# The sample tail of an encoder layer reordered around its router, and attention with the values stationary on TensorE

**Profiler page.** The page is one execution under the profiler, slowest core; times in us unless marked ns, Lnnn a source line. Parts: engine busy times, 40 slices in busy tenths (PEclk is TensorE's granted clock), DMA queues, the critical chain, the costliest instruction groups (busy, mean ns, idle before and its releaser), DMA issues.

```text
span 2381.6 us, 43487 instructions
## 1 busy us (share of the span) xinstructions
PE 2293.4 (96%) x17700; PEld 2137.3 (90%) x17700; DVE 1556.0 (65%) x2008; ACT 1348.9 (57%) x1930; POOL 442.7 (19%) x302
## 2 busy tenths in 40 slices
PE   7999999999999995799999999999999999999997
PEld 6887788788878894799999999999999999999997
DVE  5443332312134382688888888888888888888884
ACT  6024453423231242577777777777777777777773
POOL 1032211344430173001101111110110110110110
PEclk9999999999999997899999999999999999999998
DMA  8211110233353354689889889889988988988982
GB/s 209 51 38 27 35 31 13 64 100 106 84 172 134 124 152 168 235 295 326 297 299 317 301 301 319 297 298 299 322 293 299 318 301 301 320 296 301 296 300 75
DMA packets 398211, 506.87 MB, mean 213 GB/s; under 512 B 32659, under 2 KB 254506, under 8 KB 398033
## 3 DMA queue, kind: packets, MB, share of 16 engines
q1 hardware_dynamic: 390464, 478.91, 60.4%
q0 software_dynamic: 7568, 25.44, 4.7%
HBM read 478.94 MB, written 25.36 MB: 212 GB/s over the span
## 4 chain that ended last, share of the span: by engine, by line
PE 94%; DVE 2%; DMA 1%; POOL 1%; ACT 1%; issue 1%; SPq 0%; DVEq 0%; POOLq 0%
PE ps L2035 38%; PE ps L1698 25%; PE ps L2041 18%; PE ps L1932 4%; PE ps L1724 2%; PE ps L1846 1%; PE ps L1856 1%; PE ps L2026 1%; PE ps L2028 1%; PE ps L2074 1%; PE ps L2075 1%; DMA m_raw<-in_w_in 0%; POOL w_lo L569 0%; PE ps L1943 0%; DMA xg_s<-xn_dram,idx_gather 0%
## 5 line engine op out<-in xcount | busy, mean ns | idle before, releaser
L569 DVE TENSOR_TENSOR w_lo<-raw,w_hi 128x2048 bf16<-128x2048 f32 x380 | 862.2, 2285 | 118.2 <-ACT w_hi L1134 118.2
L1134 ACT ACTIVATE w_hi<-raw 128x2048 fp32r<-128x2048 f32 x384 | 725.3, 1906 | 0.0
L2035 PE MATMUL ps<-x_hl,w_hi 128*128 128x320 f32 x4096 | 664.8, 315 | 3.5 <-DVE x_hl L1612 3.5
L2035 PEld LDWEIGHTS ps<-x_hl,w_hi 128*128 128x128 f32 x4096 | 603.5, 189 | 3.8 <-issue 3.8
L2041 PE MATMUL ps<-x_b,w_lo 128*128 128x160 bf16 x4096 | 336.3, 233 | 0.0
L2035 PE MATMUL ps<-act_hl,w_hi 128*128 128x320 f32 x2048 | 319.8, 312 | 0.0
L2041 PEld LDWEIGHTS ps<-x_b,w_lo 128*128 128x128 bf16 x4096 | 296.6, 98 | 12.6 <-issue 0.2
L2035 PEld LDWEIGHTS ps<-act_hl,w_hi 128*128 128x128 f32 x2048 | 300.7, 188 | 0.0
L1153 ACT ACTIVATE lows<-ps 128x320 f32<-128x320 f32 x256 | 111.8, 437 | 196.7 <-PE ps L2041 196.6
L922 POOL DMA_INDIRECT y_out<-ye_p,idx_scatter x16 | 49.8, 3115 | 743.4 <-DVE ye_s L1621 743.4
L2041 PE MATMUL ps<-act_b,w_lo 128*128 128x160 bf16 x2048 | 162.9, 233 | 0.0
(11 more groups left out here) (247 smaller groups left out, 2722.5 us busy)
## 6 DMA issues: line engine op xcount, KB each, us to landing
raw<-in_w_g SPq DMA_DIRECT2D x64, 2048.0 KB, 8.3
raw<-in_w_u SPq DMA_DIRECT2D x64, 2048.0 KB, 10.8
raw<-in_w_d SPq DMA_DIRECT2D x64, 2048.0 KB, 10.2
m_raw<-in_w_in SPq DMA_DIRECT2D x48, 512.0 KB, 5.0
h_raw<-in_w_in SPq DMA_DIRECT2D x12, 512.0 KB, 4.1
m_w<-in_w_na SPq DMA_DIRECT2D x24, 256.0 KB, 2.7
m_w<-in_w_fo SPq DMA_DIRECT2D x24, 256.0 KB, 2.8
x_in<-in_x SPq DMA_DIRECT2D x10, 512.0 KB, 4.4
```

The source lines that it names most:

```text
L569: engine.tensor_tensor(unit(w_lo, v), raw_half(v), unit(w_hi, v).bitcast(F32), ALU.subtract)\
L1134: act.activation(unit(w_hi, w), raw_half(w), ACT.Copy).then_inc(hi_ready, 1)
L2035: pe.matmul(out, unit(w_hi, v)[:, k, cols], hl[:, k, :, :].rearrange("p a n -> p (a n)"), start=k == 0, stop=False)
```

**Starting point.**

| what | value |
|---|---|
| time, median of 3 runs (lowest to highest) | 2384.03 us (2383.4 to 2386.74) |
| the profiled execution: its time / its span | 2383.43 us / 2381.6 us |
| mean granted TensorE clock | 0.982 |
| busy share: TensorE, VectorE, ScalarE, GpSimd | 96%, 65%, 57%, 19% |
| TensorE matmuls busy in 900 to 920 / 920 to 940 / 940 to 960 / 960 to 980 us | 15.89 / 8.19 / 0.00 / 15.37 us |
| granted clock in the same four stretches | 0.95 / 0.50 / 0.50 / 0.68 |
| sample gather, from issue to landing, shortest / median / longest of 16 | 4.0 / 7.8 / 8.5 us |

**Computes.**

```python
q = rmsnorm(q.reshape(B, S, N_HEADS_NA, HEAD_DIM), q_norm_g)
k = rmsnorm(k.reshape(B, S, N_HEADS_NA, HEAD_DIM), k_norm_g)
o_na = neighborhood_attention(q, k, v, rpb) @ w_na_out   # softmax(q k' + bias) v over 8x16 neighbours
...
merged = jax.nn.sigmoid(ga) * o_na + jax.nn.sigmoid(gf) * o_f
x = x + merged @ w_out
h2 = rmsnorm(x, norm2_g).reshape(B * S, D)
x = x + expert_choice_ffn(h2, w_router, w_gate_e, w_up_e, w_down_e).reshape(B, S, D)
...
aff = jax.nn.softmax((h @ w_router).astype(jnp.float32), axis=-1)
gates, idx = lax.top_k(aff.T, cap)      # 16 experts; cap is 128 of the prompt, 32 of the sample
xe = h[idx]
ye = (jax.nn.silu(xe @ wg) * (xe @ wu)) @ wd             # for each expert
```

**Patch.** In attention the values (128 keys x 64 columns of a head) become the stationary operand and the transposed probabilities the moving one, so that the product comes out turned already, the two heads of a pair in the two halves of the partitions. The transposes back and the division of the result are gone; instead VectorE multiplies the probabilities (128 x 256 or 128 x 384) with the reciprocal of the row sum before they are transposed.

In the tail, the output product of the last tile is made by column halves, with the transposes and the router of tile 8 between them. The last two tiles are turned before they are scaled, and their logits are scaled instead. The prompt rows of expert 0 are gathered as soon as the gates' last product is done, turned and split ahead of the sample's; the sample's rows are gathered as soon as their list stands. ScalarE makes two of the first four high parts before the last tiles' norms, and VectorE, not GpSimd, makes the four remainders. The loads of raw weights wait for less or for other things.

```diff
@@ -719,17 +724,19 @@
                 next_branches(q)
             sp.wait_ge(m_branch, 6 * KT)
             expert_load(0, 0)
-            for t in range(PT_TILES, NT):
-                store_x1(t)
-                store_xn(t)
+            store_x1(PT_TILES)
+            store_xn(PT_TILES)
+            store_x1(NT - 1)
             sp.wait_ge(o_mm, NT)
-            for c in range(1, RAW_SLOTS - 1):
-                expert_load(0, c)
+            expert_load(0, 1)
+            store_xn(NT - 1)
+            expert_load(0, 2)
             for u in range(2):
                 sp.wait_ge(x1_stored[u], 16 * (NT // 2))
                 sp.wait_ge(xn_stored[u], 16 * (NT // 2))
             sp.wait_ge(o_tr, NT)
             sp.wait_ge(o_log, NT)
+            sp.wait_ge(gathered, 32)
             expert_load(0, RAW_SLOTS - 1)
 
             def wait_chunk_split(e, c):
@@ -739,9 +746,10 @@
                         wait_split(sp, e, v)
                         apart(sp, sp_passed)
...
@@ -879,17 +887,27 @@
                     pool.affine_select(out=anti[:, :], in_=anti[:, :], compare_op=ALU.not_equal, fill=1.0,
                                        base=1 - P, pattern=[[1, P]], channel_multiplier=1).then_inc(anti_ready, 1)
 
+            xg_count = sem("gather_cols")
+            sc_count = sem("scatter_cols")
+
+            pool.wait_ge(first_idx, 1)
+            pool.tensor_copy(idx_gather[:, 0:1], idx_t[:, 0, 0:1]).then_inc(xg_count, 1)
+            pool.wait_ge(m_gate, 6 * KT)
+            for u in range(2):
+                pool.wait_ge(xn_stored[u], 16 * (PT_TILES // 2))
+            pool.wait_ge(xg_count, 1)
+            pool.indirect_dma_start(xg_first[:, :], None, xn_dram[0:S_PROMPT, :],
+                                    bass.IndirectOffsetOnAxis(idx_gather[:, 0:1], 0)).then_inc(gathered, 16)
             pool.wait_ge(o_mm, NT)
             pool.memset(xg_s[:, :], 0.0).then_inc(xs_cleared, 1)
-            for v in range(LEAD):
-                low_part(pool, 0, v, first_units)
             pool.wait_ge(xs_cleared, 1)
-            pool.wait_ge(cols_ready, 1)
             for u in range(2):
                 pool.wait_ge(xn_stored[u], 16 * (NT // 2))
                 pool.wait_ge(x1_stored[u], 16 * (NT // 2))
-            xg_count = sem("gather_cols")
-            sc_count = sem("scatter_cols")
+            pool.wait_ge(first_idx, 2)
+            pool.indirect_dma_start(xg_s[0:CAP_S, :], None, xn_dram,
+                                    bass.IndirectOffsetOnAxis(idx_gather[0:CAP_S, 1:2], 0)).then_inc(gathered, 16)
+            pool.wait_ge(cols_ready, 1)
...
+            first_p, first_s = slice(CAP_S, CAP), slice(0, CAP_S)
+            for v in (0, 2):
                 high_part(0, v, first=True)
+            for t in range(PT_TILES, NT):
+                token_norm(t)
+            act.wait_ge(r_shifted, 2)
+            act.activation(exp_tok[:, PT_TILES:NT, :], log_tok[:, PT_TILES:NT, :], ACT.Exp).then_inc(r_exp, 1)
+            act.preload_act_table(ACT.Silu)
+            act.wait_ge(x_out, 2)
+            act.activation(x_hl[:, :, 0, first_p], x_f[:, :, first_p], ACT.Copy).then_inc(first_x, 1)
+            high_part(0, 1, first=True)
+            act.activation(x_b[:, :, first_p], x_f[:, :, first_p], ACT.Copy).then_inc(first_x, 1)
+            high_part(0, 3, first=True)
 
             def token_high(n):
                 act.wait_ge(x_out, 3 * n + 3)
                 act.activation(x_hl[:, :, 0, :], x_f[:, :, :], ACT.Copy).then_inc(x_hi_ready, 1)
                 act.activation(x_b[:, :, :], x_f[:, :, :], ACT.Copy).then_inc(x_b_ready, 1)
 
-            token_high(0)
+            act.wait_ge(x_out, 3)
+            act.activation(x_hl[:, :, 0, first_s], x_f[:, :, first_s], ACT.Copy).then_inc(x_hi_ready, 1)
+            act.wait_ge(first_x, 2)
+            act.activation(x_b[:, :, first_s], x_f[:, :, first_s], ACT.Copy).then_inc(x_b_ready, 1)
...
@@ -1368,27 +1391,22 @@
                     dve.wait_ge(p_exp, hp * 20 + (2 * t + 2))
                     dve.reciprocal(row_rec[:, u:u + 2], row_sum[:, u:u + 2]).then_inc(p_rec, 1)
 
-                def normalise(t):
-                    u = 2 * t % P_SLOTS
-                    dve.wait_ge(p_rec, hp * NT + (t + 1))
+                def scaled(j):
+                    nk, u = TILES[j // 2][1] * P, j % P_SLOTS
+                    dve.wait_ge(p_rec, hp * NT + (j // 2 + 1))
                     apart(dve, dve_passed)
+                    dve.tensor_scalar(p_sb[u][:, 0:nk], p_sb[u][:, 0:nk], row_rec[:, u:u + 1], None, ALU.mult)\
+                       .then_inc(p_scaled, 1)
+
+                def attended(t):
                     dve.wait_ge(pv_done, hp * 20 + (2 * t + 2))
-                    if t >= 2:
-                        dve.wait_ge(o_turned, hp * NT + t)
-                    dve.tensor_tensor(o_rows[t % 2][:, :].rearrange("p (h n) -> p h n", n=DH),
-                                      bank(t % 2, P).rearrange("p (h n) -> p h n", n=DH),
-                                      row_rec[:, u:u + 2].rearrange("p (h o) -> p h o", o=1)
-                                      .broadcast_to([P, 2, DH]), ALU.mult).then_inc(o_scaled, 1)
-
-                def attended(t):
-                    dve.wait_ge(o_turned, hp * NT + (t + 2))
                     if t < PT_TILES:
                         out = onaT_p[:, bass.ds(hp, 1), :].rearrange("p o (r c) -> p (o c) r", c=GRID)\
                             [:, TILE_COLS * t:TILE_COLS * t + TILE_COLS, :]
-                        src = bank(t % 2, P, first=P).rearrange("p (c r) -> p c r", r=ROWS)
+                        src = bank(t % 2, P).rearrange("p (c r) -> p c r", r=ROWS)
                     else:
                         out = onaT_s[:, bass.ds(hp, 1), P * t - S_PROMPT:P * t - S_PROMPT + P]
-                        src = bank(t % 2, P, first=P).rearrange("p (o n) -> p o n", o=1)
+                        src = bank(t % 2, P).rearrange("p (o n) -> p o n", o=1)
                     dve.tensor_scalar(out, src, 1.0, None, ALU.mult).then_inc(o_out, 1)
 
                 for j in range(AHEAD):
@@ -1396,15 +1414,19 @@
                 for c in range(len(CHUNKS)):
                     value_rows(c)
                 for t in range(NT):
-                    reciprocals(t)
+                    if t == 0:
+                        reciprocals(0)
+                        for j in range(2):
+                            scaled(j)
                     for j in (2 * t + AHEAD, 2 * t + AHEAD + 1):
                         if j < 20:
                             add_bias(j)
-                    if t >= 1:
-                        normalise(t - 1)
+                    if t + 1 < NT:
+                        reciprocals(t + 1)
+                        for j in (2 * t + 2, 2 * t + 3):
+                            scaled(j)
                     if t >= 2:
                         attended(t - 2)
-                normalise(NT - 1)
                 attended(NT - 2)
                 attended(NT - 1)
 
...
+            def scaled_logits(t):
+                u = t % 2
+                dve.wait_ge(o_log, t + 1)
+                dve.wait_ge(o_stat, t * 3 + 3)
+                dve.tensor_scalar(log_tok[:, t, :], bank(4 + 2 * u, EXPERTS), rstd[:, u:u + 1], None, ALU.mult)\
+                   .then_inc(o_logc, 1)
+
+            def last_residual(half):
+                cols = slice(BANK * half, BANK * half + BANK)
+                dve.wait_ge(r_loaded[1], 16 * (NT // 2))
+                dve.wait_ge(o_log, NT - 2)
+                return dve.tensor_tensor(x1[1][:, cols], bank(2 + half), x_res[1][:, cols], ALU.add)
+
+            def first_low(v, highs):
+                dve.wait_ge(hi_ready, highs)
+                dve.tensor_tensor(unit(w_lo, v), raw_half(v), unit(w_hi, v).bitcast(F32), ALU.subtract)\
+                   .then_inc(first_units, 1)
+
+            def first_prompt(half):
+                k0 = KT // 2 * half
+                dve.wait_ge(x_tr, half + 1)
+                times_gain(x_f[:, k0:k0 + KT // 2, CAP_S:CAP], bank(half).rearrange("p (k n) -> p k n", n=P),
+                           g2_sb[:, k0:k0 + KT // 2], P).then_inc(x_out, 1)
...
+            first_low(0, 1)
+            residual(PT_TILES)
+            first_low(2, 2)
+            normed(PT_TILES)
+            dve.wait_ge(last_mm, 1)
+            last_residual(0).then_inc(last_x1, 1)
+            dve.wait_ge(o_xn, PT_TILES + 1)
+            gained(PT_TILES)
+            dve.wait_ge(last_tr, 1)
+            times_gain(h2T_last[:, 0:KT // 2, :], bank(6).rearrange("p (k n) -> p k n", n=P), g2_sb[:, 0:KT // 2], P)\
+                .then_inc(last_h2, 1)
+            dve.wait_ge(o_mm, NT)
+            last_residual(1).then_inc(o_x1, 1)
+            scaled_logits(PT_TILES)
+            dve.wait_ge(o_tr, NT)
+            times_gain(h2T_last[:, KT // 2:KT, :], bank(7).rearrange("p (k n) -> p k n", n=P), g2_sb[:, KT // 2:KT], P)\
+                .then_inc(o_h2, 1)
+            normed(NT - 1)
```

(152 more changed lines are left out.)

**Estimate beforehand.** TensorE, or what it waits for, was taken to set both changed stretches. Attention's 13 us and the tail's 24 us (6 - 1 + 13 + 3 + 3) made 37 us saved: 2347 us, range 2336 to 2361 us.

**Effect.** The kernel now needs 1.8% less time.

The changed kernel takes 2340.03 us (median of four runs, 2339.35 to 2340.74) against 2384.2 us of the kernel before on the same chip: a ratio of 0.9819, 95% interval 0.9807 to 0.983, or 44 us less. The profiled execution has a span of 2337.5 us against 2381.6 us.

The account below looks back on a forecast made before the run.

Parts of the forecast that it names:

- The attention loop: Attention's 40 inner tiles: 0.3 to 0.4 us saved in each and a shorter drain per head pair, less a later start: 13 us.
- The gather behind the four remainders: Tail, sample's list to gather: 15.4 us were GpSimd's four remainders and a slow cast; about 2 us stay, 13 us saved.
- the slow cast: Tail, between list and gather: a cast beside GpSimd's four remainders, counted with them as the 15.4 us wait.
- The router of the last tile: Tail, last tile's output product to logits: interleaved halves let its router follow the product sooner, about 6 us saved.
- Gather and what follows it: Tail: gather from 7.9 us to between 4.0 and that; landing to first product from 7.2 to about 4 us; 3 + 3 saved.
- Softmax and choice: Tail, after the last logits: 9.1 us as before, plus 1 us for the prompt's tokens.
- VectorE's two more passes: Attention, each tile: two passes over 384 elements, about 0.3 to 0.38 us each; VectorE's sum stays below the new period.
- less a later start: Attention: a later start, given no size of its own, subtracted within the 13 us saved.
- The way to the other side: Scaling paces attention, 18 us lost, and the fourth raw chunk's stall eats the tail's gain: 2400 us; chance of slower 0.02.

**Why the prediction was right, and where its terms were off.**

The forecast was 2347 us (2336 to 2361), from 13 us in attention and 24 us in the tail; measured were 2340.0 us, 44 us less than before. The main cause of the gain is the sample tail between the output product and the first expert, which lost 28.9 us (77.0 to 48.1 us), and within it the gather of the sample's rows, issued 1.0 us after its list in place of 15.4. The attention loop made 11.2 us of the difference between the two traces, and 12.6 us measured alone (2369.2 us against 2381.8); the changed tail with the old attention loop gained 25 us (2356.4 us against 2381.8). The two mechanisms were the ones forecast. That the sum came within 7 us is partly luck: the tail gave 4.9 us more than counted, attention about as much as counted by two errors, and 4 us fell in stretches that had no term.

**The gather behind the four remainders: right in size, and the main cause.** The prediction said that of the 15.4 us between the sample's list and its gather about 2 would stay. 1.0 stayed. It put this down to GpSimd's four weight remainders and a slow cast beside them, which is what stood in the way. But moving them to VectorE is not what freed the gather. With the four remainders on VectorE and started at the moment the list was done, the kernel before gained 3.7 us, because GpSimd's copy of two numbers then took 8.71 us; with the same four on VectorE behind the gathers' issue it gained 16 us (2368.25 against 2384.63 us) and the copy took 0.18 us. The change makes two of the four ahead of the list, during the output product, and two once the gather's issue has begun, and that is its worth. The prediction named the slow cast (3.85 us) as part of the wait and did not read it as what it was: two engines that shut each other out.

**The router of the last tile: 8.9 us, where 6 were counted.** The stretch from tile 8's output product to the last logits went from 37.4 to 28.5 us. With the product in one piece again it was 33.1 us, so the column halves make 4.6 us of it, and 5 us of the time (ratio 0.984 against 0.9819). The other 4.3 us are put down to the turn before the scaling and the scaled logits, which take ScalarE's norm and VectorE's scaling off the chain; that is read off the traces and no run has it by itself. The term was too small by a part that the prediction left out, the clock: before, it was 0.50 from 920 to 930 us, and the routers took 3.6 us for 16 short products; in the changed kernel tile 8's took 1.7 us and tile 9's two halves 1.9 us together, at the full clock. The Trainium skill, "TensorE: Matmul & The Clock Gate", What's actually happening, tells of a gate that halves the array's clock by how busy it is; the trace agrees, with 1.69 us at 1.00 and 3.61 us at 0.50 for 16 products of the same size.

**Gather and what follows it: 6.0 us, where 6 were counted.** The gather took 5.6 us in place of 7.9 (counted: 5), and from its landing to the product 3.4 us in place of 7.2 (counted: 4). GpSimd's issue of it took 3.63 us beside VectorE's remainder, 0.89 us before, so here too some may be left. Softmax and choice grew by 0.4 us, where 1 was counted.

**The attention loop: 13 us counted, 12.6 us measured alone, by two errors that cancel.** That the value products get no dearer, and that 64 stationary columns may load faster, was under-sized: twelve loads of 64 columns take 0.63 us, not 1.42, so an inner tile went from 3.06 to 2.46 us, 0.60 saved where 0.3 to 0.4 were counted. VectorE's two more passes took 0.75 us a tile, as counted, and do not pace an undisturbed tile: VectorE is busy for 5.95 of the 7 us from 195 to 202, while TensorE's matmuls show no gap. Against it, "less a later start" was under-sized as well, and this is the step that missed what GpSimd does: wherever GpSimd splits a weight, the scaling beside it is slow, and since the change TensorE waits for the scaling. At the start of the first three head pairs it took 1.88 us for 0.61, TensorE stood still for 2.06 us, and its clock fell in the tiles behind. With that scaling moved ahead of the values' copies the kernel took 2330.9 us, 9 us less than the changed one; a pair became 3 us shorter. In the middle of the fourth pair three tiles were scaled in 3.48, 1.95 and 1.85 us for 0.75, and that pair saved 1.4 us (25.9 to 24.5), where the first two saved 4.1 each; this was not taken out by any run.

**The way to the other side** had the scaling pace attention at 3.5 us a tile and the fourth raw weight chunk stall the first expert. The first came only in those three disturbed tiles of the fourth pair, whose transposes start 3.2 to 4.0 us apart, and not because VectorE had too much to do: an inner tile takes 2.46 us elsewhere. The second did not come: the experts took 1412.7 us after 1413.3.

**What was in no term:** 1.0 us ahead of attention, which is no part of the change, as kernels with either half of it alone start attention there too (181.3 and 180.9 us, after 182.3); and 2.4 us between attention and the tail. These 2.4 us go with a granted clock of 1.00 in place of 0.91 from 800 to 820 us; what brings it down is open.

**What to carry to other kernels.**

Before moving work off a busy GpSimd, ask what VectorE and GpSimd each do at that moment: four subtractions on VectorE with two operands in SBUF, ahead of a gather, delayed it nearly as GpSimd's own work had (3.7 us gained, against 16 us behind the issue), so look for a place behind the gather's issue or well before the list is done. The same holds for a new pass on VectorE that TensorE will wait for: see whether GpSimd works beside it. A tiny operation with a long duration in the timeline, such as a cast of 16 numbers for each partition in 3.85 us, marks such a place. For many small products, try the narrower operand as the stationary one: here twelve value products took 0.81 us for 1.29. And fill TensorE's waits between short steps with a large product cut in halves, since a gap costs its own length and then the clock: without the halves 4.6 us were lost in this tail.

**What the runs showed of the hardware that was not expected.**

- GpSimd's copy of 128x2 took 0.18 us with VectorE's four operations behind it, and 8.71 us, to their end, when they had started 0.2 us ahead: it did not get in between them.
- VectorE's scaling, a pass with one large operand, was held by GpSimd too: two passes over 128x256 took 1.88 us beside a GpSimd subtraction and 0.61 us without, two over 128x384 up to 3.48 us and 0.75 us without.
- An idle gap of 2.06 us on TensorE, at full clock before it, was followed by a granted clock of 0.66 on average from 190 to 195 us.
